# Shift and scale of the first modulation in two blocks of 512 channels, and ada rows issued from GpSimd, in a transformer layer on eight cores

## Chip, cores and metric

One Trainium2 chip, all 8 of its NeuronCores, each running the same program on its own tokens; nothing is exchanged between them. The metric is the device time in microseconds of the slowest core, as a median over runs.

## What is computed

One layer over 1024 latent tokens (16 rows by 64 columns) and 256 context tokens, all fp32. What matters here is how it begins:

```
mod = silu(c) @ ada_w + ada_b                      # 6 x 1024: sh1, s1, g1, sh2, s2, g2
h   = rmsnorm(x, norm1_g) * (1 + s1) + sh1         # the same for context with c_ctx
u_pool, q, k, v, gate_pool, gate_na = split(h @ w_in)
merged = sigmoid(gate_pool) * (pool(u_pool) @ w_branch_pool) + sigmoid(gate_na) * (attention(q, k, v) @ w_branch_na)
x  = x + g1 * (merged @ w_out)
x  = x + g2 * (relu(h2 @ w1) ** 2 @ w2),  h2 = rmsnorm(x, norm2_g) * (1 + s2) + sh2
```

The attention is over a neighbourhood of 8 x 16 positions with a bias and all context keys; `c` and `c_ctx` give two columns of modulation for latent and context tokens.

## The kernel before

**Tiling.** A core holds 640 tokens as columns (3 tiles of 128 latent tokens, of which the middle one is its own, and 2 tiles of context), and 1024 channels as 8 partition tiles `k` in `xT`. Every fp32 product is done as three fp32r matmuls on a high and a low part of each operand (`three`, lines 475 to 477): ScalarE (ACT) rounds to the high part, VectorE (DVE) subtracts to get the low part. Weights come as 112 "units" of 128 x 1024 (512 KB), each split in place in one of 13 ring slots: ACT writes `w_hi` (line 806), DVE `w_lo` (line 991), TensorE (PE) uses it, and a DMA refills the slot.

**Stages.** Start: the eight `xT` tiles are squared (ACT, line 815) and added up (DVE, line 1035), PE sums over partitions (line 543), DVE makes the reciprocal root and five diagonal matrices (line 1055), PE spreads them over the partitions (line 550), ACT copies the result to `rms_inv` (line 829). K: for each channel tile `k`, 5 token tiles by 3 matmuls with the units `U_K`. Then Q (8 tiles of 3 matmuls), V (two passes, tiles 0 and 1, then 2 to 4, units `U_V`), P (the pooling inputs, units `U_P`), eight attention heads with the 16 gate units `U_GP`, `U_GN` between their steps, branches, output and MLP.

**Shift and scale.** sh1 and s1 come from 16 tiles `ada_t` of 128 x 1024. In the kernel before, two tiles hold all 1024 input channels of shift and scale of one 128-channel output tile `k`. `t_high` (ACT, line 822) and `t_low` (DVE, line 1045) split them, `ada1(k)` (PE, lines 527, 528) multiplies them with four columns of `c`, 16 matmuls of 256 columns, `copy_row(k)` (DVE, line 1039) takes the row of 4 x 256 out of PSUM, `turn_ada1(k)` (PE, line 535) turns it into columns, `modulate(k)` (DVE, lines 1065, 1069) adds the bias and makes the gain. So `k` needs tiles 2k and 2k+1 alone. `h` follows: `normalise` (DVE, line 1058), shift and scale (ACT, line 835, two instructions), high part (DVE, line 1081), low part (DVE, line 1083). In the K loop PE runs `turn_ada1(k+1)` and `ada1(k+2)` ahead of the matmuls of `k`.

**Ada rows.** The other four parts (g1, sh2, s2, g2) come from 32 tiles `ada_r` through a ring of 4 slots; DVE adds each into `acc` with `sum_to` (lines 1005, 1011). 11 are summed in K, 8 between Q and P, 5 ahead of the first head (`sum_to(R_BEFORE_HEADS)`, line 1193), one with each head.

**Order.** All orders are written out by hand, engine by engine, and each engine takes its instructions in order. All loads are issued by SyncE (SP) in one queue: `xT` first (line 387), then `ada_t` (line 359), units (line 382) and ada rows (line 369) mixed; a row load waits until DVE has used the row four before it, and what stands behind it on SP waits too. GpSimd (POOL) does only the pooling windows (lines 446 to 459), once ACT has copied a group of P's output to `up` (line 892). Ahead of the heads DVE runs `split_to(U_GP + 1)`, `sum_to(24)`, `split_to(U_GP + 3)`, `soften(0)` (line 1182), and PE `gate_unit(0)`, `scores(0)`, `scores(1)` (lines 642, 643), `gate_unit(1)`.

## Time and profile before

| | us |
|---|---|
| median of 3 runs (lowest, highest) | 354.33 (352.33, 360.17) |
| the profiled execution | 352.03 |
| span of its slowest core, core 5 | 350.3 |
| spans of the eight cores | 342.7 to 350.3 |
| busy on core 5: PE, DVE, ACT, POOL | 309.1, 275.8, 196.5, 18.5 |

The span runs from the first to the last instruction of a core. Busy times of PE are modelled ends of pipelined matmuls, so starts and the distance between starts are read rather than durations. L475 is line 475 of the kernel before.

### The profile page before, as it was taken

The page shows a single profiled execution, that of the slowest core. Times are in us where ns is not written, and L with a number is a line of the kernel's source. Part 1 is how long each engine was busy: PE and PEld are TensorE (multiplying, and loading weights), DVE is VectorE, ACT ScalarE, POOL GpSimd, SP SyncE. Part 2 cuts the span into 40 slices and gives each one's busy share as a digit, 9 for nine tenths or more (in the row PEclk, how much of TensorE's full clock was granted, in tenths as well). Part 3 has the DMA queues.
Part 4 walks back from the last instruction along what each step waited for, and adds up shares of the span by engine and source line. Part 5 has one row for each costly group of instructions (what it writes and reads, how often), then busy time and mean ns, then how long its engine had stood idle before and what let it go on. Part 6 is the DMA issues. An engine that isn't in the chain of part 4 may idle for free.

```text
span 350.3 us, 3862 instructions; the slowest of 8 cores (342.7 to 350.3 us)
## 1 busy us (share of the span) xinstructions
PE 309.1 (88%) x1396; PEld 242.4 (69%) x1396; DVE 275.8 (79%) x393; ACT 196.5 (56%) x254; POOL 18.5 (5%) x32
## 2 busy tenths in 40 slices
PE   0189987997299999889999999999999999999995
PEld 0156765775188889867777886568788888887754
DVE  0678999979999835757667789885899977977882
ACT  3676644267306046156656586741978858767840
POOL 2000000000000000089100000000000000000000
PEclk9999999899778888868888888887689999999998
DMA  7999968699900698699999958819599999999911
GB/s 182 313 346 335 333 191 237 203 255 324 327 5 1 186 293 302 179 322 334 326 346 312 344 179 233 299 33 298 218 281 311 347 314 357 322 319 352 339 60 60
DMA packets 26230, 90.35 MB, mean 258 GB/s; under 512 B 3042, under 2 KB 4194, under 8 KB 26212
## 3 DMA queue, kind: packets, MB, share of 16 engines
...
q8 instruction: 11, 0.18, 0.2%
...
## 4 chain that ended last, share of the span: by engine, by line
PE 56%; DVE 25%; DMA 11%; ACT 3%; SPq 2%; issue 2%; DVEq 0%; ACTq 0%
PE ps L475 14%; PE ps L476 13%; PE ps L477 13%; DVE w_lo L991 9%; DMA raw<-in_units 8%; DVE acc L1011 4%; DMA ada_t<-in_ada_t 3%; PE ps L657 3%; PE ps L642 2%; DVE w_lo L1045 2%; DVE ada_lo L1045 2%; PE ps L650 2%; DVE xT L1058 1%; PE ps L739 1%; SPq L387 1%
## 5 line engine op out<-in xcount | busy, mean ns | idle before, releaser
L991 DVE TENSOR_TENSOR w_lo<-raw,w_hi 128x1024 fp32r<-128x1024 f32 x112 | 132.0, 1226 | 13.2 <-ACT w_hi L806 13.2
L806 ACT ACTIVATE w_hi<-raw 128x1024 fp32r<-128x1024 f32 x112 | 116.3, 1062 | 45.1 <-DMA raw<-in_units 44.4
L475 PE MATMUL ps<-w_hi,hi_h 128*128 128x512 f32 x88 | 38.2, 434 | 12.3 <-DVE w_lo L991 12.3
L1011 DVE SCALAR_TENSOR_TENSOR acc<-ada_r,c_silu,acc 128x1024 f32<-128x1024 f32 x30 | 38.4, 1279 | 3.8 <-DMA ada_r<-in_ada_r 2.9
L476 PE MATMUL ps<-w_hi,lo_h 128*128 128x512 f32 x88 | 37.2, 422 | 0.0
L477 PE MATMUL ps<-w_lo,hi_h 128*128 128x512 f32 x88 | 36.8, 418 | 0.0
L475 PEld LDWEIGHTS ps<-w_hi,hi_h 128*128 128x128 f32 x88 | 18.2, 207 | 18.3 <-DVE w_lo L991 13.8
L475 PE MATMUL ps<-w_hi,aT_hi 128*128 128x512 f32 x64 | 25.8, 403 | 1.7 <-DVE aT_lo L1301 1.0
L475 PE MATMUL ps<-w_hi,h_hi 128*128 128x512 f32 x64 | 26.9, 420 | 0.0
L477 PE MATMUL ps<-w_lo,h_hi 128*128 128x512 f32 x64 | 26.1, 408 | 0.0
L476 PE MATMUL ps<-w_hi,h_lo 128*128 128x512 f32 x64 | 26.1, 408 | 0.0
L476 PE MATMUL ps<-w_hi,aT_lo 128*128 128x512 f32 x64 | 25.0, 390 | 0.0
L477 PE MATMUL ps<-w_lo,aT_hi 128*128 128x512 f32 x64 | 25.0, 390 | 0.0
L835 ACT ACTIVATE xT<-xT,mod,gain 128x384 f32<-128x384 f32 (+1 forms) x16 | 9.7, 651 | 22.9 <-DVE gain L1069 22.9
L477 PEld LDWEIGHTS ps<-w_lo,hi_h 128*128 128x128 f32 x88 | 18.4, 209 | 4.0
L476 PEld LDWEIGHTS ps<-w_hi,lo_h 128*128 128x128 f32 x88 | 18.3, 208 | 3.5
L527 PE MATMUL ps<-w_hi,c_parts 128*4 128x256 f32 x64 | 18.2, 314 | 0.1
L543 PE MATMUL ps<-pack,xsum 128*128 128x1 f32 x10 | 2.3, 351 | 16.5 <-DVE xsum L1035 16.5
L475 PEld LDWEIGHTS ps<-w_hi,aT_hi 128*128 128x128 f32 x64 | 12.0, 188 | 6.8 <-DVE w_lo L991 2.7
L475 PE MATMUL ps<-w_hi,own_hi 128*128 128x512 f32 x32 | 15.7, 490 | 0.3 <-DVE w_lo L991 0.3
L475 PEld LDWEIGHTS ps<-w_hi,h_hi 128*128 128x128 f32 x64 | 12.9, 202 | 3.4 <-issue 0.9
L476 PEld LDWEIGHTS ps<-w_hi,h_lo 128*128 128x128 f32 x64 | 12.9, 201 | 2.8 <-issue 0.2
...
## 6 DMA issues: line engine op xcount, KB each, us to landing
raw<-in_units SPq DMA_DIRECT2D x112, 512.0 KB, 9.5
ada_r<-in_ada_r SPq DMA_DIRECT2D x32, 512.0 KB, 10.2
ada_t<-in_ada_t SPq DMA_DIRECT2D x8, 512.0 KB, 11.3
raw<-in_ada_t SPq DMA_DIRECT2D x8, 512.0 KB, 11.7
...
pack<-in_pack SPq DMA_DIRECT2D x1, 771.0 KB, 13.9
xn<-in_x SPq DMA_DIRECT2D x1, 512.0 KB, 9.7
```

What stands on the lines that cost most here:

```text
L475: mm(o, xh, wh, start=first, stop=False)
L476: mm(o, xl, wh, start=False, stop=False)
L477: return mm(o, xh, wl, start=False, stop=last)
L527: mm(o, c, ada_hi[n % ADA_RING][:, w], start=(4 * half + e == 0), stop=False)
L642: mm(bank[2 * n][:, HALF - LAT:HALF], qrT[r, j, :], kT[r, j, 0:LAT], start=True, stop=True)
L650: last = nc.tensor.transpose(flat[:, 4 * HALF + t * P:4 * HALF + (t + 1) * P], prob[:, h % 2, t * P:(t + 1) * P], ident[:, :])
L657: last = mm(bank[2 * (h % 2) + 1][:, CTX:CTX + HD], probT[:, h % 2, t * P:(t + 1) * P], v[:, t, h * HD:(h + 1) * HD], start=(t == 0), stop ...
L806: fn(w_hi[s][:], raw[s][:], ACT.Copy).then_inc(hi_done, 1)
L835: fn(xT[:, k, x], xT[:, k, x], ACT.Identity, bias=mod1[:, k, c:c + 1], scale=gain1[:, k, c:c + 1]).then_inc(h_full, 1)
L991: TT(w_lo[s][:], raw[s][:], w_hi[s][:].bitcast(F32), ALU.subtract).then_inc(lo_done, 1)
L1011: ins = STT(out=acc[:, m, :], in0=src, scalar=c_silu[:, k, 0:1], in1=acc[:, m, :], op0=ALU.mult, op1=ALU.add)
L1045: TT(ada_lo[n % T_RING][:], ada_t[n % T_RING][:], ada_hi[n % ADA_RING][:].bitcast(F32), ALU.subtract)\
```

## The change

The 16 `ada_t` tiles are cut in another way: tile `n` now holds one input channel tile (`n % 8`) and 512 output channels of shift and of scale, for block `n // 8`. So shift and scale of the first four `k` need the first eight tiles, those of the last four the last eight. PE does 4 matmuls of 512 columns for a tile in two banks. The two rows of 4 x 512 are taken out by DVE (shift) and ACT (scale), turned with 8 matmuls instead of 2, and `modulate` runs twice instead of eight times. All eight tiles of block 0 stand ahead of K; those of block 1 stand in K ahead of k = 1 (tiles 8 to 10), k = 2 (11 to 13) and k = 3 (14, 15), and the second turn ahead of k = 4.

Besides: the high part of `h` goes from DVE to ACT; the `xT` loads go from SP to ACT's queue; the ada row loads go from SP to GpSimd's queue, the first of them behind a wait for the 12th tile, 22 of the 32 ahead of the first pooling window, rows 22 and 23 behind that window, and one behind each of the others; only 4 rows are summed in K (before 11), one behind it, three between the rotations of K, and ten between the splits of P. `sum_to(24)` ahead of `split_to(U_GP + 3)` stays.

```diff
-R_WITH_K = (0, 0, 1, 1, 1, 2, 2, 4)
+BLOCK_T = KD
+KB_HALF = KD // 2
+R_IN_K, R_BEFORE_HEADS = 4, 24
+R_AFTER_T = 12
...
@@ sync
-        for n in range(KD):
-            sp.dma_start(xT[:, n, :], a["xT"][n]).then_inc(d_x[n], 16)
+        load_t(BLOCK_T)
+        load_unit(U_K)
+        load_t(4)
+        load_unit(U_K + 1)
+        load_t(4)
+        load_unit(U_K + 2)
+        load_unit(U_K + 3)
...
@@ gpsimd
+        pool.wait_ge(ada_t_used, R_AFTER_T)
+        load_r(22)
         pool.wait_ge(d_late, 16)
         for g in range(NG):
             pool_window(g)
+            load_r(24 + g)
+        load_r(ADA_R)
...
@@ tensor
+        def ada1(n):
+            b, kk = n // BLOCK_T, n % BLOCK_T
...
+            pe.wait_ge(t_lo_done, n + 1)
             for m in range(2):
+                o, w = bank[5 + b + m][0:4, :], slice(m * HALF, (m + 1) * HALF)
+                mm(o, c_parts[:, kk, :], ada_hi[n % ADA_RING][:, w], start=(kk == 0), stop=False)
+                last = mm(o, c_parts[:, kk, :], ada_lo[n % T_RING][:, w], start=False, stop=(kk == BLOCK_T - 1))
+            last.then_inc(ada_t_used, 1)
...
         def before_k(k):
-            if k + 1 < KD:
-                turn_ada1(k + 1)
-            if k + 2 < KD:
-                ada1(k + 2)
+            for n in ((), (8, 9, 10), (11, 12, 13), (14, 15))[k] if k < 4 else ():
+                ada1(n)
+            if k == 4:
+                turn_ada1(1)
...
@@ scalar
+        for n in range(KD):
+            act.dma_start(xT[:, n, :], a["xT"][n]).then_inc(d_x[n], 16)
...
+        def scale_row_out(b):
+            act.wait_ge(ada_t_used, BLOCK_T * (b + 1))
...
+            fn(mod_row[:, 1, :], bank[6 + b][0:4, :], ACT.Copy).then_inc(scale_row, 1)
...
+            act.wait_ge(h_full, 2 * k + 2)
+            fn(hi_h[:, k, :], xT[:, k, :], ACT.Copy).then_inc(h_hi_done, 1)
...
+        t_high(0, 2)
         act.wait_ge(ms_ready, 1)
...
         act.wait_ge(rb_ps, 1)
         fn(rms_inv[:, :], flat[:, 0:T], ACT.Copy).then_inc(rb_copied, 1)
+        t_high(4, 8)
+        scale_row_out(0)
+        split_to(U_K + 1)
+        hidden_in(0)
+        t_high(8, 11)
...
@@ vector
+        t_low(2, 6)
         dve.wait_ge(rb_copied, 1)
         normalise(0)
+        t_low(6, 8)
+        shift_row_out(0)
...
         for t in range(BLOCKS):
             if t:
                 split_to(U_V + 2 + t)
+                sum_to(R_IN_K + 2 + t)
...
-        sum_to(R_FIRST + 5)
-        split_to(U_P + 2)
-        sum_to(R_FIRST + 8)
-        split_to(U_GP)
+        for n in range(4):
+            sum_to(R_IN_K + 6 + 2 * n)
+            split_to(U_P + 1 + n)
+        sum_to(18)
```

**Where instructions stand.** The start of SP's queue before; `ada_t` and some `raw` buffers hold the tiles, `raw_74` the first K unit, `ada_r` rows:

```order
L384 DMA c_col<-in_c_col 128x16
L385 DMA pack<-in_pack 128x322
L387 DMA xT<-in_xT 128x640 x8
L389 DMA acc<-in_ada_row 1x2x1024 [waits acc_zero]
L359 DMA ada_t_113<-in_ada_t 128x1024
L359 DMA ada_t_114<-in_ada_t 128x1024
L359 DMA ada_t_115<-in_ada_t 128x1024
L359 DMA ada_t_116<-in_ada_t 128x1024
L382 DMA raw_74<-in_units 128x1024
```

and after the change (ACT's queue has the eight `xT` loads as its first instruction):

```order
L373 DMA c_col<-in_c_col 128x16
L374 DMA pack<-in_pack 128x322
L358 DMA ada_t_113<-in_ada_t 128x1024
L358 DMA ada_t_114<-in_ada_t 128x1024
L358 DMA ada_t_115<-in_ada_t 128x1024
L358 DMA ada_t_116<-in_ada_t 128x1024
L358 DMA raw_78<-in_ada_t 128x1024
L358 DMA raw_79<-in_ada_t 128x1024
```

The tile loads no longer stand behind the `xT` loads in one queue, but beside them in another.

ACT before, from the last square to the first shift and scale of `h` (`w_hi_104` to `107` take the high parts of the tiles):

```order
L815 ACTIVATE xsq<-xT 128x640 [waits xsum_done,d_x7]
L822 ACTIVATE w_hi_104<-ada_t_113 128x1024 [waits d_t0]
L822 ACTIVATE w_hi_105<-ada_t_114 128x1024 [waits d_t1]
L826 ACT_TABLE_LOAD
L826 ACTIVATE rt<-ms 128x5 [waits ms_ready]
L822 ACTIVATE w_hi_106<-ada_t_115 128x1024 [waits d_t2]
L822 ACTIVATE w_hi_107<-ada_t_116 128x1024 [waits d_t3]
L829 ACTIVATE rms_inv<-ps 128x640 [waits rb_ps]
L822 ACTIVATE w_hi_104<-raw_78 128x1024 [waits ada_t_used,d_t4]
L822 ACTIVATE w_hi_105<-raw_79 128x1024 [waits ada_t_used,d_t5]
L835 ACTIVATE xT<-xT,mod_54,gain_55 128x384 [waits gain_ready,xr_done]
```

and after, from the copy of `rms_inv` on:

```order
L846 ACTIVATE rms_inv<-ps 128x640 [waits rb_ps]
L824 ACTIVATE w_hi_104<-raw_78 128x1024 [waits ada_t_used,d_t4]
L824 ACTIVATE w_hi_105<-raw_79 128x1024 [waits ada_t_used,d_t5]
L824 ACTIVATE w_hi_106<-raw_80 128x1024 [waits ada_t_used,d_t6]
L824 ACTIVATE w_hi_107<-raw_81 128x1024 [waits ada_t_used,d_t7]
L830 ACTIVATE mod_row<-ps 4x512 [waits ada_t_used]
L806 ACTIVATE w_hi_100<-raw_74 128x1024 [waits d_w0]
L836 ACTIVATE xT<-xT,mod_54,gain_55 128x384 [waits gain_ready,xr_done]
L836 ACTIVATE xT<-xT,mod_54,gain_55 128x256
L839 ACTIVATE hi_h<-xT 128x640 [waits h_full]
L824 ACTIVATE w_hi_104<-ada_t_113 128x1024 [waits ada_t_used,d_t0]
```

Four tiles and a row stand behind the copy and ahead of the first `h`, where two tiles stood, and a tile of block 1 follows.

GpSimd after the change, from its last row load ahead of the windows (`up`, `win`, `dT` are the pooling buffers); before, it had no loads:

```order
L428 DMA ada_r_68<-in_ada_r 128x1024 [waits ada_r_used]
L438 ISA
L438 TENSOR_TENSOR up_148<-up_148,pack 128x4 [waits u_copied,d_late]
L438 TENSOR_TENSOR up_148<-up_148,pack 128x4
L441 TENSOR_TENSOR win_153<-up_148 128x16x15 [waits p_own]
L448 TENSOR_TENSOR win_153<-win_153,pack 128x16x8 [waits p_own]
L451 TENSOR_TENSOR dT<-win_153,up_148 128x128 [waits p_own]
L428 DMA ada_r_69<-in_ada_r 128x1024 [waits ada_r_used,d_ready]
L428 DMA ada_r_70<-in_ada_r 128x1024 [waits ada_r_used]
```

The loads of rows 22 and 23 stand behind the first window, which waits for `u_copied`.

## Rows read from the trace of the kernel before

**Rows 1.** PE's waits from 20 to 150 us: total, times, longest
```profile
PE ps L475 <- DVE w_lo L991: 12.3, 5, 6.7
```
**Rows 2.** Timeline of DVE in the K loop: start, us, engine, line, operation
```profile
45.86 1.22 DVE L991 TENSOR_TENSOR w_lo<-raw,w_hi 128x1024 fp32r<-128x1024 f32 x1
46.99 0.82 DVE L1058 TENSOR_TENSOR xT<-xT,rms_inv 128x640 f32<-128x640 f32 x1
...
48.00 0.41 DVE L1039 COPY mod_row<-ps 4x256 f32<-4x256 f32 x1
48.34 2.34 DVE L1045 TENSOR_TENSOR ada_lo<-ada_t,w_hi 128x1024 fp32r<-128x1024 f32 x2
50.60 1.27 DVE L1011 SCALAR_TENSOR_TENSOR acc<-ada_r,c_silu,acc 128x1024 f32<-128x1024 f32 x1
51.80 0.47 DVE L1081 CAST hi_h<-xT 128x640 fp32r<-128x640 f32 x1
52.31 0.83 DVE L1083 TENSOR_TENSOR lo_h<-xT,hi_h 128x640 fp32r<-128x640 f32 x1
```
**Rows 3.** Timeline of PE from the start to V
```profile
16.54 2.27 PE L543 MATMUL ps<-pack,xsum 128*128 128x1 f32 x10 [16.54 <-DVE xsum L1035]
...
21.77 2.50 PE L550 MATMUL ps<-diag,pack 128*128 128x128 f32 x10 [1.04 <-DVE diag L1055]
...
33.93 0.46 PE L475 MATMUL ps<-w_hi,hi_h 128*128 128x512 f32 x1
...
50.74 0.60 PE L535 MATMUL ps<-pack,mod_row 4*128 4x2 f32 x4
...
61.57 0.71 PE L475 MATMUL ps<-w_hi,hi_h 128*128 128x512 f32 x1 [2.18 <-DVE w_lo L991]
...
83.12 0.50 PE L475 MATMUL ps<-w_hi,hi_h 128*128 128x512 f32 x1 [2.09 <-DVE w_lo L991]
...
95.59 0.79 PE L475 MATMUL ps<-w_hi,hi_h 128*128 128x512 f32 x1 [6.70 <-DVE w_lo L991]
```
**Rows 4.** All engines from 10 to 20 us: last the clock, DMA share and GB/s
```profile
10.00:20.00 10.00, 3.40 (x16) 2.93 (x17) 7.34 (x9) 7.00 (x8) 0.00 (x0) 1.00 1.00 321
```
**Rows 5.** Timeline of ACT, first and last square, copy, first shift and scale
```profile
6.54 0.74 ACT L815 ACTIVATE xsum<-xT 128x640 f32<-128x640 f32 x1 [3.92 <-DMA xT<-in_xT]
...
14.80 0.74 ACT L815 ACTIVATE xsq<-xT 128x640 f32<-128x640 f32 x1 [0.21 <-DMA xT<-in_xT]
...
24.31 0.70 ACT L829 ACTIVATE rms_inv<-ps 128x640 f32<-128x640 f32 x1 [1.51 <-PE ps L550]
...
27.98 1.21 ACT L835 ACTIVATE xT<-xT,mod,gain 128x384 f32<-128x384 f32 x2 [0.42 <-DVE gain L1069]
```
**Rows 6.** Timeline of DVE behind K: head sums, and the last V unit's low part
```profile
86.39 3.05 DVE L1102 TENSOR_REDUCE ssq<-sq 128x8 f32<-128x512 f32 x5
...
103.49 1.22 DVE L991 TENSOR_TENSOR w_lo<-raw,w_hi 128x1024 fp32r<-128x1024 f32 x1
```
**Rows 7.** Timelines of SP, ACT, POOL, PE and DVE between P and the heads
```profile
132.45 8.57 SPq L369 DMA_DIRECT2D ada_r<-in_ada_r  x2
...
148.71 1.30 ACT L892 ACTIVATE up<-ps 128x256 f32<-128x256 f32 x4
...
151.51 0.48 POOL L459 TENSOR_TENSOR dT<-win,up 128x128 f32<-128x128 f32 x1
...
150.15 1.51 PE L642 MATMUL ps<-kT,qrT 64*128 64x384 f32 x4 [2.28 <-ACT up L892]
...
152.49 0.42 DVE L1181 TENSOR_REDUCE cmax<-ps 128x1 f32<-128x256 f32 x1 [2.42 <-PE ps L643]
```
**Rows 8.** DMA issues of the page: KB each, median us to landing
```profile
ada_r<-in_ada_r SPq DMA_DIRECT2D x32, 512.0 KB, 10.2
...
x_out<-ytmp SPq DMA_DIRECT2D x2, 256.0 KB, 2.0
```
**Rows 9.** The chain that ended last, shares of the span by line
```profile
PE ps L475 14%; PE ps L476 13%; PE ps L477 13%; DVE w_lo L991 9%; DMA raw<-in_units 8%; DVE acc L1011 4%; DMA ada_t<-in_ada_t 3%; PE ps L657 3%; PE ps L642 2%; DVE w_lo L1045 2%; DVE ada_lo L1045 2%; PE ps L650 2%; DVE xT L1058 1%; PE ps L739 1%; SPq L387 1%
```

More of the change, by code:

```diff
@@ L350, in _ @@
     def _(sp):
[L351 removed]
+        next_t = 0
         def load_t(count):
@@ L437, in _, with load_r @@
             G.memset(acc[:, m, :], 0.0).then_inc(acc_zero, 1)
+        next_r = 0
+        def load_r(end):
+            nonlocal next_r
+            for n in range(next_r, end):
+                if n >= ADA_RING:
+                    pool.wait_ge(ada_r_used, n - ADA_RING + 1)
+                pool.dma_start(ada_r[n % ADA_RING][:], a["ada_r"][n]).then_inc(d_r[n % ADA_RING], 16)
+            next_r = end
         def pool_window(g):
@@ L545, in _ @@
         pe.wait_ge(c_lo_done, 1)
-        ada1(0, (0,))
+        ada1(0)
+        ada1(1)
         for t in range(NT):
@@ L815, in _, with t_high @@
             fn(xsq[:, k % 2, :] if k else xsum[:, :], xT[:, k, :], ACT.Square).then_inc(sq_done, 1)
-        def t_high(k):
-            for n in (2 * k, 2 * k + 1):
+        def t_high(first, last):
+            for n in range(first, last):
                 act.wait_ge(d_t[n % T_RING], 16 * (n // T_RING + 1))
@@ L1072, in _, with by_block, modulate @@
-        t_low(1)
-        copy_row(0)
+        def by_block(x):
+            return x.rearrange("p (m k) c -> p m k c", k=KD)
+        def modulate(b):
+            ks = slice(KB_HALF * b, KB_HALF * (b + 1))
+            dve.wait_ge(mod1_ps, b + 1)
+            for m in range(2):
+                c = 2 * KB_HALF * m
+                own.done(TT(by_block(mod1)[:, m, ks], bank[5 + b][:, c:c + 2 * KB_HALF].rearrange("p (k c) -> p k c", c=2),
+                            ada_b[:, 0:16].rearrange("p (m k) -> p m k", k=KD)[:, m, ks].unsqueeze(2)
+                            .to_broadcast([P, KB_HALF, 2]), ALU.add))
+            own.wait()
+            STT(out=gain1[:, ks, :], in0=by_block(mod1)[:, 1, ks], scalar=1.0,
+                in1=norm_g[:, 0, ks].unsqueeze(2).to_broadcast([P, KB_HALF, 2]), op0=ALU.add, op1=ALU.mult)\
+                .then_inc(gain_ready, 1)
@@ L1084, in _ @@
+        normalise(3)
+        t_low(8, 9)
+        hidden_low(0)
+        t_low(9, 11)
+        normalise(4)
+        hidden_low(1)
+        split_to(U_K + 2)
+        t_low(11, 14)
+        hidden_low(2)
+        normalise(5)
+        t_low(14, 16)
+        hidden_low(3)
+        shift_row_out(1)
+        normalise(6)
+        normalise(7)
+        modulate(1)
+        for k in range(4, KD):
             if k % 2 == 0:
                 split_to(U_K + k // 2 + 1)
-            sum_to(R_SUMMED[k][0])
@@ L1087, in _ @@
-            if k + 1 < KD:
-                normalise(k + 1)
-                modulate(k + 1)
-            if k + 2 < KD:
-                copy_row(k + 2)
-            if k + 3 < KD:
-                t_low(k + 3)
-            sum_to(R_SUMMED[k][1])
-        sum_to(sum(R_WITH_K))
+            hidden_low(k)
+            sum_to(k - 3)
         split_to(U_V)
@@ L1120, in rotate @@
             return TT(x, x, tmp, ALU.add)
+        sum_to(R_IN_K + 1)
         for t in range(NT):
```

133 lines of the change are left out of this document (51 added, 82 removed).

## The prediction, made before the changed kernel was run

> **What bounds the kernel now.** I read the chain that ended last first [rows 9]: PE's matmuls lead, but DVE's splits (9%) and row sums (4%) are on it, and both have a place in K. PE's waits between 20 and 150 us [rows 1] say how much that costs PE directly: 12.3 us in 5 waits, all for `w_lo`, the longest 6.7. The timelines place them [rows 3]: 2.18 us ahead of 61.57, 2.09 ahead of 83.12 (the first Q matmul), 6.70 ahead of 95.59 (the first V matmul). K's first matmul is at 33.93, K's last ends at 83.12 - 2.09 = 81.0. From K's first to V's first matmul pass 61.7 us. DVE is full in that loop: one k with a row [rows 2] has, by starts, 1.1 for half the k (a unit), 0.74, 0.4, 2.3, 1.2, 0.4 and 0.8, some 6 to 7 us, while PE needs 15 matmuls at 0.229 = 3.4, a turn of 0.6 and two tiles of 1.9, so 5.9. Both engines are close to each other. After V's start PE runs dense to the end of P, so a shift of V's start goes on to P. The start is a chain of another kind: the last `xT` tile is squared at 14.80 and K begins 19.1 us later [rows 3, 5].
>
> **Term 1, the loads of x.** Between 10 and 20 us the 16 DMA engines are busy at a share of 1.00 with 321 GB/s, from one queue [rows 4]. A second queue adds nothing to that; it only decides whose bytes go first. Before, x (8 x 320 KB) had the engines to itself: squares at 6.54 to 14.80, 1.18 us each [rows 5]. Now eight tiles of 512 KB (one for each x) are issued on SP at the same time. Lower bound: x keeps its pace and only gains the 0.9 us by which it is issued earlier, last square at 13.9. Upper bound: x and tiles share row by row, so that an x lands with a tile: 832 KB at 321 to 345 GB/s, 2.4 to 2.6 us each; the first at about 5, the last at 22.5. With engines already full I take the upper end, 22.5, call it X.
>
> The Trainium skill says the same of several issuing engines (DMA: Bandwidth & Descriptors, "Issuing engines are not separate DMA queues"): their DMAs run on the same 16 engines and interleave, and only issue time is saved. Its "Queues, rings and completion order" says that an engine takes turns between queues, packet by packet. By that rule X is 22.5; by a rule of first issued, first served it would be some 14. No row of this trace has two busy queues.
>
> **Term 2, from X to K's first matmul.** Walk: last square and add 1.7, PE's sums 2.3 (X+4.0) [rows 3], two tiles on PE (before: half of two tiles' work) at 0.43 a matmul, to X+7.4; the five diagonal products stand behind them and take up to 2.5 (X+9.6); copy 0.7 (X+10.3) [rows 5]. ACT then has four tile splits at 1.05 (X+14.5); DVE may not normalise before its low part of tile 5, so tiles 4, 5, normalise, 6, 7 end at X+16.8 [rows 2]. PE's last tile 0.9 (17.7); the two rows out 0.7 on DVE and ACT side by side (4 x 256 took 0.41) (18.5); the turn has 8 products where 2 took 0.54 to the next start, 2.2 (20.7); three small DVE instructions 0.6; shift and scale 1.2 [rows 5]; high part on ACT 0.75 (no row has it; ACT's squares of the same size are the nearest, and the DVE cast of 0.47 [rows 2] is the other end). DVE has a tile of block 1 (tile 8, whose high part stands behind h's on ACT) ahead of `hidden_low(0)`: 1.05 + 1.2, then 0.8. K begins at X+26.4 = 48.9, where it was at 33.9: **+15.0** (+6.4 with x at its old pace).
>
> **Term 3, from K's first to V's first matmul.** DVE loses 8 casts (about 4 us), 8 row copies for 2, 8 modulations for 2, and 7 of 11 row sums (8.4 us) [rows 2]; what is left (8 low parts, 3 units, 5 normalisations, 8 tiles, 4 rows) is 28 us in K, ACT's share about the same, so PE is the bound: 120 matmuls at 0.229 = 27.5, eight tiles at 4 x 0.229 = 7.3, the second turn 2.2. New is a wait at k = 4: the turn cannot start before k = 3 is done on PE (it stands behind it in order), and then modulate 0.6, shift and scale 1.2, high part 0.75, low part 0.8 and 0.3 of semaphores are exposed, 3.6 with PE idle. Sum 40.6. PE's clock adds: behind the idle 2.18 us at 61.57 matmuls start 0.43 apart, half speed, the lower of its two levels (1.2 and 2.4 GHz), until 65.3, 9 of them, 1.8 us lost; behind 6.70 at 95.59 the same [rows 3]. The new idle times ahead of K (some 5 us) and at k = 4 will each cost that, of which the row at 61.57 was inside the old 61.7: 3.6. K's end is 44.2 behind its start. Behind it the Q units are already split (the SP wait for the 16th tile now ends before k = 3), so Q doesn't wait; the squares start at once, and what the trace shows from the first head sum to V (86.39 to 95.59 = 9.2) [rows 3, 6] comes with 0.6 for the first square and a semaphore: 9.9 from K's end to V instead of 14.6. Together 54.1 against 61.7: **-7.6**.
>
> **Term 4, V.** Two row sums (2.5) now stand ahead of rotation 1, and the low part of V's last unit behind it. It ended at 104.7, V's start + 9.1 [rows 6]; now +11.6. PE needs it after 36 matmuls, 9 of them slow, + 10.0: **+1.6** (0 to 2.5).
>
> **Term 5, P to the heads.** Before, SP held units behind row loads (132.45, 8.57 us for two issues) and PE waited 2.28 us for `up`; PE's P ended at 147.9 - 1.6 for one gate unit = 146.2, call it E, and `soften(0)` began at 152.49 = E+6.3 [rows 7]. Now unit loads come early, so `up` is copied from E+0.4, the first window ends about 2.9 later (151.99 against 149.1) [rows 7], and only then GpSimd issues rows 22 and 23, for which DVE waits in `sum_to(24)`. Queued behind it on DVE are the low parts of gate units 1 and 2 and `soften(0)`, and PE waits for both. Landing of a row: between 2.0 us and 10.2 us [rows 8]; engines are little used then (the unit loads behind a bias load wait for `soften(0)`), so the nearest is the first x, issued at about 1.6 and used at 6.54 [rows 5], 4.9. So row 22 at E+8.2, row 23 1.6 later, a sum 1.2, two splits 2.3: `soften(0)` at E+13.3, **+7.0** (+3.7 to +12.3). What follows in heads, branches and MLP is unchanged and shifts with it.
>
> A price for such loads from the Trainium skill (same page, "Anatomy of one DMA — SWDGE (gpsimd) path"): fixed 2.0 us plus bytes at 436 GB/s, so an estimate of 3.2 us for 512 KB. By it term 5 would be +5.3; no row here has a load from GpSimd.
>
> **Sum.** 15.0 - 7.6 + 1.6 + 7.0 = +16.0 us. The profiled execution had 352.03 with a span of 350.3, so 368.0 with a span of 366.3. The median of the three runs shown is 354.33, 2.3 above the profiled one; I stay with the profiled base.
>
> **Rivals.** *x keeps its pace.* For it: x is issued first on its queue. Against: full engines. X = 13.9, term 2 becomes +6.4, total +7.4: 359.4. *The waits are cheap.* Rows land in 2.0 us (term 5 +3.7) and the clock does not fall at K's start and at k = 4 (term 3 -11.2): +9.1, 361.1. *Faster: loads free of each other.* Place: SP's queue behind V. DMA of units is 8% of the chain [rows 9], 28 us, some of it because SP stood in row loads [rows 7]. If a third of it (9.3) comes back in P, heads and MLP, and x keeps its pace, rows land in 2.0 us and the clock holds (6.4 - 11.2 + 1.6 + 3.7 = +0.5), then 343.2. It decides from the point where heads run faster than the 7 us each that they take now. Against: the ring of 13 slots lets nothing be banked over long stretches. *The change does not do what it says:* K stays bound by DVE because tiles and h parts wait for each other across ACT; term 3 near 0: 375.6.
>
> **How the numbers follow.** Chances: forecast 0.48, x at its pace 0.17, cheap waits 0.18, faster rival 0.08, DVE still the bound 0.09. What a measurement of this kernel can tell from no change is about 2%, 7 us: slower means above about 361 against the median shown. The forecast and the last case are slower nearly whole (0.55), cheap waits and x at its pace each about half (0.19 together, as they lie at the bound); within 2%: 0.18; faster 0.08. Slower 0.74. The range leaves out the faster rival and the top: 355 to 375.
>
> **What would show each step.** Last square at about 22 (term 1), K's first matmul near 49 (2), no `w_lo` wait within K but one wait of 3 to 4 us with `h` at k = 4, none ahead of Q, V about 54 us behind K's start (3), DVE waiting for the landing of an ada row behind the first window, `soften(0)` 13 us behind P's end (5). The forecast is wrong if the last square stays at 15, if K begins before 42, or if rows 22 and 23 are there when P ends.

## The result, and the profile after

The changed kernel took 378.06 us (median of 4; 376.72 to 382.94) beside 353.93 us of the kernel before (median of 4): 1.070 times the time of before, interval 1.068 to 1.073. Measured again on two chips, it took 377.16 (1.048, 1.041 to 1.056) and 367.90 us (1.037, 1.032 to 1.043); intervals are at 95%. Medians are over all executions; ratios leave out the slow ones, in which one die (cores 0 to 3, or 4 to 7) lagged behind the other at a lower clock or the time stood well above the fastest. The profiled execution below had 376.72 with a span of 374.8 on core 4. It is set beside the prediction and beside the profile of the 367.90 us measurement, called `after_third`; starts in us:

| | before | predicted | after | after_third |
|---|---|---|---|---|
| last square of x (X) | 14.80 | 22.5 | 26.07 | 25.24 |
| K's first matmul | 33.93 | 48.9 | 51.45 | 51.05 |
| V's first matmul | 95.59 | 103.0 | 107.00 | 105.87 |
| P's end (E) | 146.1 | 155.1 | 159.0 | 154.0 |
| `soften(0)` | 152.49 | 168.4 | 173.47 | 171.25 |
| end of the span | 350.3 | 366.3 | 374.8 | 367.3 |

**The start.** From 10 to 20 us the DMA engines are as full as in [rows 4], with 329 GB/s:

```profile
10.00:20.00 10.00, 0.00 (x0) 0.00 (x0) 2.48 (x3) 2.54 (x4) 0.00 (x0) 1.00 1.01 329
```

Timeline of ACT (start, us, engine, line, operation, and in brackets the idle time before it with what ended it), the answer to [rows 5]:

```profile
0.74 4.89 ACTq L810 DMA_DIRECT2D xT<-in_xT  x8
...
12.33 0.74 ACT L817 ACTIVATE xsq<-xT 128x640 f32<-128x640 f32 x1 [3.88 <-DMA xT<-in_xT]
...
26.07 0.74 ACT L817 ACTIVATE xsq<-xT 128x640 f32<-128x640 f32 x1 [3.00 <-DMA xT<-in_xT]
...
34.92 0.70 ACT L846 ACTIVATE rms_inv<-ps 128x640 f32<-128x640 f32 x1 [2.51 <-PE ps L548]
35.52 3.89 ACT L824 ACTIVATE w_hi<-raw 128x1024 fp32r<-128x1024 f32 x4
```

The first x is issued 0.9 us ahead of the first tile (0.74 and 1.64), and still the tiles of x come 2.75 us apart (12.33 to 26.07 in five steps) where they came 1.18 apart. ACT waits for each of these six.

**PE to V** (answer to [rows 3]):

```profile
27.80 2.27 PE L540 MATMUL ps<-pack,xsum 128*128 128x1 f32 x10 [27.80 <-DVE xsum L1057]
...
51.45 0.77 PE L471 MATMUL ps<-w_hi,hi_h 128*128 128x512 f32 x1 [5.62 <-DVE lo_h L1101]
...
79.57 0.76 PE L471 MATMUL ps<-w_hi,hi_h 128*128 128x512 f32 x1 [3.54 <-DVE lo_h L1101]
...
107.00 0.79 PE L471 MATMUL ps<-w_hi,hi_h 128*128 128x512 f32 x1 [3.57 <-DVE w_lo L1013]
```

PE waits for `h` at K's start and at k = 4, and nowhere for a weight between K's start and V. At k = 4, DVE and then ACT show the chain behind the second turn:

```profile
76.07 0.24 DVE L1091 TENSOR_TENSOR mod<-ps,pack 128x8 f32<-128x8 f32 x2 [3.16 <-PE ps L533]
...
78.60 0.82 DVE L1101 TENSOR_TENSOR lo_h<-xT,hi_h 128x640 fp32r<-128x640 f32 x1 [0.96 <-ACT hi_h L839]
```
```profile
76.60 1.20 ACT L836 ACTIVATE xT<-xT,mod,gain 128x384 f32<-128x384 f32 x2 [4.30 <-DVE gain L1095]
77.83 0.74 ACT L839 ACTIVATE hi_h<-xT 128x640 fp32r<-128x640 f32 x1
```

**P to the heads** (answer to [rows 7]): POOL, DVE and PE.

```profile
159.74 0.35 POOL L438 TENSOR_TENSOR up<-up,pack 128x4 f32<-128x4 f32 x2 [4.84 <-ACT up L914]
...
162.09 1.12 POOL L428 DMA_DIRECT2D ada_r<-in_ada_r  x2 [0.30 <-POOL dT L451]
```
```profile
156.34 1.28 DVE L1033 SCALAR_TENSOR_TENSOR acc<-ada_r,c_silu,acc 128x1024 f32<-128x1024 f32 x1 [1.12 <-DMA ada_r<-in_ada_r]
...
161.96 1.28 DVE L1033 SCALAR_TENSOR_TENSOR acc<-ada_r,c_silu,acc 128x1024 f32<-128x1024 f32 x1 [2.65 <-DMA ada_r<-in_ada_r]
164.32 1.62 DVE L1033 SCALAR_TENSOR_TENSOR acc<-ada_r,c_silu,acc 128x1024 f32<-128x1024 f32 x1 [1.08 <-DMA ada_r<-in_ada_r]
167.87 2.81 DVE L1033 SCALAR_TENSOR_TENSOR acc<-ada_r,c_silu,acc 128x1024 f32<-128x1024 f32 x2 [1.93 <-DMA ada_r<-in_ada_r]
170.60 2.94 DVE L1013 TENSOR_TENSOR w_lo<-raw,w_hi 128x1024 fp32r<-128x1024 f32 x2
173.47 0.41 DVE L1220 TENSOR_REDUCE cmax<-ps 128x1 f32<-128x256 f32 x1
```
```profile
172.20 0.79 PE L471 MATMUL ps<-w_hi,own_hi 128*128 128x512 f32 x1 [9.91 <-DVE w_lo L1013]
```

The sums shown are those of rows 18, 20, 21, and 22 with 23. DVE waits for one row after another, and PE 9.91 us for the low part that stands behind them. Of the 14.5 us from P's end at 159.0 to `soften(0)`, 5.7 are such waits of DVE (2.65, 1.08 and 1.93); the rest are the sums themselves (5.9) and the two splits (2.9). Two ends of the page (DMA issues, answer to [rows 8], and the chain, to [rows 9]):

```profile
ada_r<-in_ada_r POOLq DMA_DIRECT2D x32, 512.0 KB, 8.1
...
xT<-in_xT ACTq DMA_DIRECT2D x8, 320.0 KB, 13.8
```
```profile
PE ps L471 19%; PE ps L473 18%; PE ps L472 18%; DMA xT<-in_xT 6%; DVE w_lo L1013 3%; PE ps L657 3%; DMA raw<-in_units 2%; PE ps L650 2%; PE ps L522 2%; PE ps L642 2%; PE ps L523 2%; DMA ada_r<-in_ada_r 2%; PE ps L620 1%; PE ps L619 1%; PE ps L618 1%
```

PE's matmuls had 40% of the chain (14, 13, 13) and have 55% now. Part of that is the clock. The windows from 80 to 150 us (clock third from the end), core 2 of after, and then of `after_third`:

```profile
80.00:150.00 70.00, 66.43 (x280) 55.98 (x279) 55.98 (x90) 30.20 (x46) 7.99 (x16) 0.78 0.69 214
```
```profile
80.00:150.00 70.00, 63.75 (x309) 53.81 (x308) 57.58 (x91) 32.33 (x48) 8.49 (x17) 0.94 0.74 226
```

Same program and same stretch: 280 matmuls at 0.78 of the clock, 309 at 0.94. The windows from 280 to 320 us, of core 5 of before, core 4 of after and core 2 of `after_third`:

```profile
280.00:320.00 40.00, 39.18 (x182) 32.28 (x180) 31.62 (x31) 28.75 (x32) 0.00 (x0) 1.00 1.00 330
```
```profile
280.00:320.00 40.00, 40.00 (x162) 33.60 (x161) 34.66 (x35) 29.34 (x33) 0.00 (x0) 0.81 0.97 320
```
```profile
280.00:320.00 40.00, 40.00 (x187) 33.27 (x186) 36.65 (x38) 30.18 (x34) 0.00 (x0) 1.00 1.00 329
```

Late in the span before and `after_third` have the full clock and after has 0.81 of it, with 162 matmuls where they have 182 and 187.

### The profile page after: what moved, and what is told of

Read it like the earlier page. It is cut to its first block, busy times and chain, and to the rows that moved or that the text cites. A ratio compares the mean times of both kernels' runs of the same rounds, so it can differ in the third digit from the quotient of the medians.

```text
span 374.8 us, 3720 instructions; the slowest of 8 cores (371.3 to 374.8 us)
## 1 busy us (share of the span) xinstructions
PE 315.8 (84%) x1332; PEld 248.7 (66%) x1332; DVE 269.9 (72%) x369; ACT 200.1 (53%) x264; POOL 36.8 (10%) x64
## 4 chain that ended last, share of the span: by engine, by line
PE 75%; DMA 10%; DVE 9%; ACT 3%; issue 1%; ACTq 1%; POOL 0%; POOLq 0%; DVEq 0%
PE ps L471 19%; PE ps L473 18%; PE ps L472 18%; DMA xT<-in_xT 6%; DVE w_lo L1013 3%; PE ps L657 3%; DMA raw<-in_units 2%; PE ps L650 2%; PE ps L522 2%; PE ps L642 2%; PE ps L523 2%; DMA ada_r<-in_ada_r 2%; PE ps L620 1%; PE ps L619 1%; PE ps L618 1%
## 5 line engine op out<-in xcount | busy, mean ns | idle before, releaser
L806 ACT ACTIVATE w_hi<-raw 128x1024 fp32r<-128x1024 f32 x112 | 113.6, 1057 | 16.9 <-DMA raw<-in_units 16.5
L471 PE MATMUL ps<-w_hi,hi_h 128*128 128x512 f32 x88 | 40.1, 455 | 12.7 <-DVE lo_h L1101 9.2
L473 PE MATMUL ps<-w_lo,hi_h 128*128 128x512 f32 x88 | 39.1, 444 | 0.0
L428 POOL DMA_DIRECT2D ada_r<-in_ada_r x32 | 17.3, 541 | 163.8 <-DVE acc L1033 89.7
L471 PE MATMUL ps<-w_hi,aT_hi 128*128 128x512 f32 x64 | 27.8, 435 | 0.0
L473 PE MATMUL ps<-w_lo,aT_hi 128*128 128x512 f32 x64 | 27.8, 434 | 0.0
L472 PE MATMUL ps<-w_hi,aT_lo 128*128 128x512 f32 x64 | 27.7, 433 | 0.0
L540 PEld LDWEIGHTS ps<-pack,xsum 128*128 128x128 f32 x10 | 2.2, 330 | 27.8 <-issue 27.8
L1057 DVE TENSOR_TENSOR xsum<-xsum,xsq 128x640 f32<-128x640 f32 x7 | 5.8, 826 | 14.1 <-ACT xsq L817 14.1
L473 PEld LDWEIGHTS ps<-w_lo,aT_hi 128*128 128x128 f32 x64 | 14.0, 219 | 2.8
## 6 DMA issues: line engine op xcount, KB each, us to landing
xT<-in_xT ACTq DMA_DIRECT2D x8, 320.0 KB, 13.8
```

The costliest lines, as they stand in the source:

```text
L428: pool.dma_start(ada_r[n % ADA_RING][:], a["ada_r"][n]).then_inc(d_r[n % ADA_RING], 16)
L471: mm(o, xh, wh, start=first, stop=False)
L472: mm(o, xl, wh, start=False, stop=False)
L473: return mm(o, xh, wl, start=False, stop=last)
L806: fn(w_hi[s][:], raw[s][:], ACT.Copy).then_inc(hi_done, 1)
```

## The experiments

Names that begin with a_ are the changed kernel with an edit, with b_ the kernel before with one part of the change. K to V is from K's first to V's first matmul; rest is from `soften(0)` to the end of the span. Kernels that stand in one table or are compared as of one chip were measured together. Ratios are to the kernel before on the same chip.

### x back on SP's queue, and rows later

`a_x_sp`:

```diff
@@ sync, behind pack
+        for n in range(KD):
+            sp.dma_start(xT[:, n, :], a["xT"][n]).then_inc(d_x[n], 16)
@@ scalar
-        for n in range(KD):
-            act.dma_start(xT[:, n, :], a["xT"][n]).then_inc(d_x[n], 16)
```

> The changed kernel with its eight x loads back on SP's queue, ahead of the tiles; nothing else. Theory (x and tiles share full DMA engines): the last square falls back from 26.1 us to about 15, and since block 0 still needs eight tiles (7.0 MB at 330 GB/s, in by about 25), K's first matmul comes at about 40 to 41 instead of 51.4, so the time is about 366 (376.7 profiled minus 10 to 11). Rival (the start is limited by the total of bytes, or by the chain behind the last square, so that order does not matter): last square at 15 but K's first matmul still at 48 or later, time 373 or more.

`a_r_late` (and `a_both`, which has both edits):

```diff
-R_IN_K, R_BEFORE_HEADS = 4, 24
+R_IN_K, R_BEFORE_HEADS = 4, 20
@@ vector, with head h
-            sum_to(R_BEFORE_HEADS + h + 1)
+            sum_to(R_BEFORE_HEADS + 3 * (h + 1) // 2)
```

> The changed kernel with 20 instead of 24 rows summed ahead of the heads (the other 12 are spread over the eight heads, 1 or 2 each), so nothing ahead of the first head waits for rows loaded behind a pooling window. Theory (term 5: the wait for rows 20 to 23 stands ahead of the splits of gate units 1 and 2 and of soften(0)): soften(0) at about 3.5 us behind the end of P instead of 14.5, time 366 to 368. Rival (the heads are bound by DMA, so an earlier first head only waits later, or the two extra rows on DVE in a head cost it): the gain in the heads is given back, time above 372.

> Both edits together: x loads on SP ahead of the tiles, and 20 rows ahead of the heads. If the two costs are independent terms of one sum, the savings add: about 376.7 - 10.5 - 10 = 356, within 1% of the kernel before. If both moved the same wait, or the clock takes part of it, above 361.

`b_x_act` is the kernel before with x on ACT's queue:

> The kernel before with only its eight x loads moved from SP's to ACT's queue. Theory (two busy queues share the engines): last square at 22 to 26 us instead of 14.8, K's first matmul as much later (42 to 45), time +8 to +11, about 361 to 364. Rival (the late x of the changed kernel came from its eight tiles ahead of everything, not from the queue): last square within 2 us of 14.8, time unchanged.

| | us, median | ratio (interval) | X | K start | K to V | `soften(0)` | rest |
|---|---|---|---|---|---|---|---|
| a_x_sp | 357.89 | 1.007 (1.003 to 1.011) | 14.76 | 42.02 | 54.6 | 161.87 | 194.6 |
| a_r_late | 365.09 | 1.028 (1.020 to 1.037) | 25.77 | 51.09 | 54.4 | 161.78 | 201.2 |
| a_both | 354.84 | 1.004 (0.998 to 1.010) | 15.13 | 42.07 | 54.6 | 150.39 | 201.9 |
| b_x_act | 356.33 | 1.002 (0.994 to 1.009) | 21.62 | 38.00 | 61.6 | 154.37 | 197.7 |

In the changed kernel the queue of x alone costs 10.3 us (a_r_late against a_both, same chip), 9.0 of it at K's start, and these go through to the end. a_x_sp took 8 us less than the 366 expected; that figure started from 376.7 at a clock of 0.82 to 0.84, and the profile of a_x_sp has 0.93 to 0.95. In the kernel before the same edit puts X 6.8 us later, K's start 4.1, and the time 0.2%, where 8 to 11 us were expected. That the time did not follow is no sign that the 4.1 us were free: from V to P's end its profiled core took 45.9 us at a mean clock of 0.951, that of before 50.5 at 0.887. The last square of a_x_sp (in a group of three), and of b_x_act:

```profile
13.15 2.42 ACT L817 ACTIVATE xsq<-xT 128x640 f32<-128x640 f32 x3 [0.57 <-DMA xT<-in_xT]
```
```profile
21.62 0.74 ACT L815 ACTIVATE xsq<-xT 128x640 f32<-128x640 f32 x1 [2.24 <-DMA xT<-in_xT]
```

The rows are another matter. a_both begins its heads 11.5 us before a_x_sp and ends 3.0 us before it: rest grows from 194.6 to 201.9. `soften(0)` came 7.0 us behind P's end in a_r_late, not 3.5. A head with two rows on DVE takes 9.2 us from `soften` to `soften` (165.08 to 174.32) where those with one row take 6.6 to 7.8. So what is moved out from ahead of the heads is paid back in good part: the four sums that DVE no longer does there (5.1 us at 1.28 each) it does in the heads.

### Sharing or ACT's own queue (a_x_alone)

```diff
@@ sync, behind pack, ahead of the first tile
+        sp.wait_ge(d_x[KD - 1], 16)
```

> The changed kernel with one wait more: SP issues the first ada_t tile only when the last xT tile has landed; xT stays on ACT's queue. Theory (sharing: the tiles take half of the DMA engines' turns from xT): with the engines to itself the last square starts at 13 to 15 us instead of 26.07, tiles start about 12 us later than in the changed kernel, and K's first matmul is at 42 to 46, against 51.45. Rival (ACT's own queue is slower, in landing or because its squares stand behind its issues): the last square stays at 20 or later, and K starts later than 51.

```profile
15.20 0.74 ACT L818 ACTIVATE xsq<-xT 128x640 f32<-128x640 f32 x1 [0.19 <-DVE xsum L1058]
```

x comes from ACT's queue at its old pace when no tile is in flight; the last square waits for DVE, not for x. K starts at 44.75, the kernel takes 363.36 us, 4.5 less than `after_third` on the same chip, although every tile is issued later. So it is sharing. This is what the Trainium skill states (DMA: Bandwidth & Descriptors, "Queues, rings and completion order"): an engine goes round the queues that have work and takes a packet from each; by that rule whoever is issued first gains nothing once the second queue has begun, and 26.07 against 15.20 agrees.

### The changed kernel twice more, and rows late beside it

`after_again` and `after_third` are the changed kernel measured again, each on another chip; which chip the first measurement was on is not on record. `a_r_late2` (as `a_r_late`) was measured beside `after_third`.

> The changed kernel as it is, once more beside other variants on the same chip. In its first trace all cores had a granted clock of 0.82 to 0.84, while four variants run together later had 0.93 to 0.97. Theory (the low clock goes with the chip or the moment, not with the order of the instructions): clock here above 0.92, K, V and soften(0) at the same places within 1.5 us of the first trace, and the part behind soften(0) shorter by 5 to 7 us (201.3 then), so about 370. Rival (the changed order itself costs the clock): clock again 0.83 and 376 to 378.

> The changed kernel once more, beside three variants of it on the same chip. Open is why it had a granted clock of 0.81 on all eight cores from about 80 us to the end in both calls so far, while a_r_late, which is the same program up to the end of P, had 0.93 to 0.97 on a third. Theory A (that clock belongs to the chip or the moment, not to the order of the work): here this kernel and a_r_late2 show the same clock up to P's end, whichever it is; if it is full, this kernel takes 365 to 370 us, since K to soften(0) shrinks from 122.0 us towards 118. Theory B (the order after P, that is the wait of 9.9 us ahead of the heads and what follows, changes the clock of the heads): the clock differs only from 160 us on. Theory C (chance in each execution): clocks differ between executions of one kernel as much as between the two.

> Same kernel as a_r_late (only rows up to 20 are needed ahead of the heads). Theory A: clock up to P's end as in after_third; time 10 to 13 us below after_third, as soften(0) comes 10 to 12 us earlier and the heads give 0 to 1 back. Theory B: the same up to P's end, but the heads at a higher clock than in after_third, so 12 to 16 us below. Rival (part of the 10 us between a_r_late and the first runs of the changed kernel was the chip's): 6 to 9 us below.

after_again repeated the first run: 377.16 us, and 0.82 to 0.83 of the clock on all eight cores in two of its four executions; in the other two one pair of cores had 0.95 (cores 0 and 1) or 0.90 to 0.91 (2 and 3) beside six at 0.82 to 0.83. Its expectation of a clock above 0.92 falls, its rival holds there. after_third took 367.90 at 0.93 to 0.95, a_r_late2 364.27 at 0.93 to 0.96. So the program alone does not fix that clock, and what theory A says of this chip holds. But the chip alone does not either, as theory A would have it: on the chip of after_again, a_x_sp_gap had 0.89 to 0.96 and b_hi_act 0.91 to 0.97 in their profiles. What decides stays open.

a_r_late2 began its heads 9.9 us before after_third and took only 3.6 us less, below every figure expected. Where the rest goes: from `soften(0)` to the last `soften` 50.0 us instead of 47.6, and behind it 151.0 instead of 148.4. Window of after_third from 260 to 320 us:

```profile
260.00:320.00 60.00, 60.00 (x280) 49.64 (x280) 54.50 (x68) 46.04 (x57) 0.00 (x0) 0.97 0.97 316
```

There PE has no idle time, and the DMA engines are nearly full at 316 GB/s. The longest waits for units on the chain that ended last, behind 280 us, in after_third and then in a_r_late2 (start, us, what):

```profile
326.31 15.20 DMA raw<-in_units
```
```profile
292.53 11.38 DMA raw<-in_units
327.94 14.24 DMA raw<-in_units
```

In a_r_late2 the chain goes once more through the load of a unit, for 11.38 us: there the loads set the time, and not PE. That what is saved earlier counts only as far as it lets units be fetched earlier is argued from this, and no run isolates it.

### Rows 22 and 23 ahead of the first window (a_x_sp_r24)

```diff
@@ gpsimd (x as in a_x_sp)
-        load_r(22)
+        load_r(24)
```

> xT back on SP's queue ahead of the tiles, and rows 22 and 23 issued ahead of the first pooling window instead of behind it; all 24 rows are still needed before split_to(26) and soften(0). Theory (the window holds the two rows back): soften(0) starts 3 to 6 us earlier after the end of P than in a_x_sp, where it was 15.7 us, so 10 to 12.5, and the time is 3 to 6 us below a_x_sp's 357.9, about 353. Rival (the ring of four slots and the landing of a row, about 8 us, set the pace: DVE frees a slot only once it has summed the row before, and four rows in flight land every 2 to 3 us): soften(0) at least 14 us behind P's end, time 356 to 359.

362.48 us (ratio 1.014, 1.000 to 1.028), and `soften(0)` 16.9 us behind P's end, against 15.7 in a_x_sp on another chip. The rival holds for the wait; the median time lies above both ranges. POOL, then DVE:

```profile
148.30 0.53 POOL L430 DMA_DIRECT2D ada_r<-in_ada_r  x1 [2.80 <-DVE acc L1033]
151.53 0.53 POOL L430 DMA_DIRECT2D ada_r<-in_ada_r  x1 [2.71 <-DVE acc L1033]
```
```profile
149.96 1.28 DVE L1033 SCALAR_TENSOR_TENSOR acc<-ada_r,c_silu,acc 128x1024 f32<-128x1024 f32 x1 [1.95 <-DMA ada_r<-in_ada_r]
153.61 1.28 DVE L1033 SCALAR_TENSOR_TENSOR acc<-ada_r,c_silu,acc 128x1024 f32<-128x1024 f32 x1 [2.37 <-DMA ada_r<-in_ada_r]
155.97 2.90 DVE L1033 SCALAR_TENSOR_TENSOR acc<-ada_r,c_silu,acc 128x1024 f32<-128x1024 f32 x2 [1.08 <-DMA ada_r<-in_ada_r]
159.08 1.28 DVE L1033 SCALAR_TENSOR_TENSOR acc<-ada_r,c_silu,acc 128x1024 f32<-128x1024 f32 x1 [0.21 <-DMA ada_r<-in_ada_r]
```

Both rows are issued ahead of the window now, each as soon as DVE frees a slot, and DVE waits for nearly every row. It is the four slots and the landing that set the pace, about 3 us a row while units fill SP's queue. The test says less of the changed kernel than it seems: in a_x_sp the window held row 22 back for only 1.1 us, in after for 4.5 (its slot was free at 157.62, it was issued at 162.09). There too DVE lost at most the 1.93 us that it waited for it.

### The rows' queue alone (b_r_pool, b_r_pool2)

The kernel before, with its row loads taken from SP and put on GpSimd, sums where they were:

```diff
@@ sync
-            load_r(R_WITH_K[k])
...
@@ gpsimd
+        pool.wait_ge(ada_t_used, 2)
+        load_r(24)
         pool.wait_ge(d_late, 16)
         for g in range(NG):
             pool_window(g)
+            load_r(25 + g)
+        load_r(ADA_R)
```

> The kernel before with only its ada rows issued from GpSimd instead of SP (24 of them ahead of the first pooling window, as soon as the two first tiles are used, then one behind each window); x on SP, all sums where they were. Theory (two queues take turns on the DMA engines, so that a row costs 3 us in a stretch in which units fill the other queue, and the four ring slots give no more than four rows ahead): DVE waits for rows ahead of soften(0), which starts 9 to 14 us behind the end of P where it was 6.4, and the kernel takes 356 to 362 us against 353 to 356 of before. Rival 1 (rows that no longer hold back SP only help): soften(0) at most 6.4 us behind P's end and 348 to 353 us. Rival 2 (cost in K: 11 rows compete with the tiles there): K's first to V's first matmul 65 us or more where it was 61.7.

> The kernel before with only its ada rows issued from GpSimd, in more rounds. Theory (the queue by itself is no loss; rows that no longer stand between units on SP free a little): soften(0) 3.5 to 5 us behind P's end, K to V 61 to 62.5 us, ratio 0.985 to 1.0. Rival (the rows' queue costs what the first expectation said, and the run that showed less was chance): soften(0) 9 us or more behind P's end, ratio 1.01 or more.

351.95 us beside 355.73, then 351.36 beside 355.67; both without a ratio, since their executions differ too much in the clock. `soften(0)` came 4.1 and 3.7 us behind P's end (6.4 before), K to V 61.7 and 61.6. My theory falls, rival 1 holds. DVE in b_r_pool has two short waits for rows between V and `soften(0)`, 2.24 us at 121.83 and the one shown:

```profile
140.42 5.44 DVE L1008 SCALAR_TENSOR_TENSOR acc<-ada_r,c_silu,acc 128x1024 f32<-128x1024 f32 x4
147.80 1.28 DVE L1008 SCALAR_TENSOR_TENSOR acc<-ada_r,c_silu,acc 128x1024 f32<-128x1024 f32 x1 [1.94 <-DMA ada_r<-in_ada_r]
```

Its queue is that of the changed kernel, its sums are not: b_r_pool has summed 11 rows in K and sums 4 in one go at 114.14, behind the rotations of V, without a wait (5.45 us), so 9 of the 24 are left for the time beside P. The changed order has summed 8 by then and has 16 left.

### The gap at k = 4 (a_x_sp_gap, a_gap_late)

Tiles 8 to 11 ahead of k = 1, 12 to 15 ahead of k = 2, the second turn ahead of k = 3 (ACT and DVE follow); a_gap_late has the late rows too. The edit on PE, to a_x_sp:

```diff
-            for n in ((), (8, 9, 10), (11, 12, 13), (14, 15))[k] if k < 4 else ():
+            for n in ((), (8, 9, 10, 11), (12, 13, 14, 15))[k] if k < 3 else ():
                 ada1(n)
-            if k == 4:
+            if k == 3:
                 turn_ada1(1)
```

> The variant with x loads on SP, and block 1 earlier: tiles 8 to 11 ahead of k = 1, 12 to 15 ahead of k = 2, the second turn ahead of k = 3 instead of k = 4. Theory (term 3: 3.5 us idle at k = 4 for modulate, shift and scale, high and low part, and the slow matmuls behind it): the wait at k = 4 goes, K's first to V's first matmul falls from 54.6 to 49 to 51.5, time 3 to 5 us below that variant's 358, about 354. Rival (PE then waits for the low parts of the fourth tile of each batch, which ACT and DVE deliver one after the other): the wait only moves to k = 1 or 2, K to V above 53.

> The changed order with x on SP's queue, the tiles of block 1 ahead of k = 1 and k = 2, the second turn ahead of k = 3, and only 20 rows needed ahead of the heads (three for each two heads then). Theory (savings add up: a_both took 354.8, and the gap at k = 4 was worth 6 us in K to V): K to V 48.5 to 50 us, soften(0) at 143 to 146 us, time 348 to 351. Rival (what is won ahead of the heads is given back, since the last 90 us run with full DMA engines, unit by unit): soften(0) at 143 to 146 us, but the rest 204 to 208 us instead of 202, time 351 to 354.

PE's waits from 35 to 100 us in a_x_sp_gap (total, times, longest), where a_x_sp has 9.2 in 2 for `lo_h`:

```profile
PE ps L473 <- DVE lo_h L1100: 5.6, 1, 5.6
PE ps L473 <- DVE w_lo L1012: 4.4, 1, 4.4
```

The wait at k = 4 is gone (the 5.6 us are those ahead of K's first matmul, the 4.4 those ahead of V), and K to V is 48.5 (54.6 in a_x_sp). The time of a_x_sp_gap is unclear (360.74, ratio 0.97 to 1.05). a_gap_late took 352.63, ratio 0.989 (0.984 to 0.993), a_both 1.004 (0.998 to 1.010): some 1.5%, 5 us. The two were on different chips, each compared with the kernel before there. K to V was 50.8 in a_gap_late on core 0, whose clock was 0.88 from 60 to 80 us, and 48.7 on core 6 of the same execution, where it was 1.00: the 2 us go with the clock. `soften(0)` came at 149.58, not at 143 to 146, and the time is above the 348 to 351 expected.

### The high part of h on ACT (b_hi_act, b_hi_act2, b_hi_row), and the best version

```diff
@@ scalar
+            act.wait_ge(h_full, 2 * k + 2)
+            fn(hi_h[:, k, :], xT[:, k, :], ACT.Copy).then_inc(h_hi_done, 1)
@@ vector
-            dve.wait_ge(h_full, 2 * k + 2)
-            V.tensor_copy(hi_h[:, k, :], xT[:, k, :]).then_inc(h_hi_done, 1)
```

> The kernel before with only the high part of h moved from DVE to ACT. Theory (K is bound by DVE in the kernel before, 0.45 us of cast in each of 8 k, but PE needs 5.9 of each 6 to 7 us): DVE is relieved of 3.6 us, ACT's copy of 0.74 us takes the place of a cast of 0.45 in each chain, so K's first to V's first matmul falls from 61.7 by 1 to 3 us, time -1 to -3. Rival (the chain shift and scale, high, low, then modulate of the next k is what binds, and it becomes longer by 0.3 a step): K to V unchanged or up to 2 us longer.

> The kernel before with only the high part of h moved from DVE to ACT, once more, in more rounds and beside b_hi_row. Theory (K is bound by DVE; 8 casts of 0.47 us leave it, and half of that comes back as the wait for ACT): K's first to V's first matmul 59 to 60 us as in the first run (61.7 before), time 0.97 to 0.985 of before. Rival (the first run's 0.977 was chance): 0.99 to 1.01.

> As b_hi_act2, and the eight row copies (0.41 us each) from DVE to ACT too. Theory (DVE still bounds K in b_hi_act2): K to V 3 us shorter again, 56 to 57.5 us, and the time 1 to 3 us below b_hi_act2. Rival (PE bounds K by now, 15 matmuls, two tiles and a turn for each k, 5.9 us): K to V within 1 us of b_hi_act2 and no difference in time; a copy that stands behind a tile split on ACT could even delay the turn and cost 1 us.

b_hi_act: 351.29 us, 0.977 (0.971 to 0.982), K to V 59.5. On another chip 352.18, 0.991 (0.987 to 0.994), K to V 59.5 again, rest 202.0: K to V is the theory's, the ratio is the rival's, and which of the two ratios is nearer the truth stays open. b_hi_row 355.43, 0.997 (0.993 to 1.002), K to V 61.0 on core 6, whose clock was 0.81 from 60 to 80 us, and 60.0 on cores 0 and 4 of the same execution, where it was 1.00. The expectation that DVE alone still bounds K falls with it: with the row copies off DVE, K to V at the full clock became no shorter but 0.5 us longer, within the 1 us that the rival names. Whether PE is the bound then or the copies are late behind ACT's tile splits was not told apart. `b_hi_r_pool` joins b_hi_act and b_r_pool:

> The kernel before with two parts of the change: ada rows issued from GpSimd and the high part of h on ACT. Theory (the parts add up, K to V 59.5 us and soften(0) 4 us behind P's end): ratio 0.975 to 0.99, time 347 to 351. Rival (what is won ahead of the heads is given back in the last 90 us, where the DMA engines are full): soften(0) at 147 to 149 us and a rest of 203 to 205 us, ratio 0.99 to 1.0.

348.83 us beside 355.67, 0.982 (0.975 to 0.989). The profiled execution: K 33.34, V 92.82, P's end 144.65, `soften(0)` 148.30. The theory holds: K to V 59.5, `soften(0)` 3.7 us behind P's end. This is faster than both kernels. One more mix, `best1` (the gap edit, tiles earlier on ACT, more rows summed behind K and in V), was an attempt to beat before with the new order:

> A version made from the readings so far: x loads on SP, block 1 earlier as in the variant before, high and low part of tiles 4 and 5 ahead of the copy of rms_inv, the low part of h ahead of tile 8, rows 22 and 23 loaded ahead of the first window, and three rows more summed behind K in the time in which DVE waits for the squares. Theory: K's first matmul at 38 (42.0 without), V's at 87 to 88, soften(0) at 142 to 145, time 341 to 345, faster than the kernel before by 2.5 to 3.5%. Rival (row loads through a ring of four land too slowly for ten rows in P, whatever stands ahead): soften(0) above 150, time above 349.

Its four executions took 350.32 to 358.27 (median 356.99), too far apart for a ratio, and none near 345. K began at 37.81 as expected, V at 90.66 instead of 87 to 88, `soften(0)` at 150.69 instead of 142 to 145, so the rival's signs hold. It does show `soften(0)` 9.7 us behind P's end, with three rows more summed ahead of P and rows 22 and 23 ahead of the window, against 14.5 after.

## Why the prediction was right or wrong

The direction and the order of events up to V were right. The time was 10 us too low in two of three measurements. The predicted span of 366.3 is 8.5 us below that of after, and by the terms this is (with rounding) +3.6 in term 1, -1.0 in term 2, +1.5 in term 3, -0.1 in term 4, +1.2 in term 5 and +3.4 behind `soften(0)`. So two steps failed: the size of term 1, and the assumption that what follows `soften(0)` is unchanged.

- **Term 1** (last square of x). The mechanism was right, the size was not: 22.5 was the upper bound and 26.07 came. The step "an x lands with a tile", 2.4 to 2.6 us each from 5 us on, was short twice: the third x was squared at 12.33, not at about 10, and the five steps from there took 2.75 on average. In b_x_act, whose tiles were issued from 3.37 us on instead of 1.64, X was 21.62.
- **Term 2** (X + 26.4): X + 25.4. The five diagonal products took less than I gave (1.6 us for 2.5), so the copy began at X + 8.9 for 9.6.
- **Term 3** (54.1 for K to V): 55.6 at the low clock, 54.8 in after_third. The wait at k = 4 was 3.54 for 3.6, none for `w_lo` in K and none ahead of Q, as said. I had missed that this wait can be had for a few moved instructions: it and the clock that it costs were worth 6.1 us of K to V in a_x_sp_gap at the full clock.
- **Term 4** (V + 1.6). V to P's end was 50.5 before, 52.0 after and 48.2 in after_third; the clock moves it by more than the term.
- **Term 5** (`soften(0)` at E + 13.3): 14.5 and 17.2. The sequence foretold is in the trace: window, two issues at E + 3.1, DVE on row 22 at E + 8.9. But the reason given, that the window holds rows 22 and 23 back, is a small part of the cost: DVE waits 1.93 us for row 22, behind 2.65 and 1.08 for rows 20 and 21, which no window held, and without the window nothing is gained in a_x_sp_r24. Nor is it the queue (b_r_pool). What the runs leave, argued and not shown, is that 16 rows remain for P, through four slots, beside units at full DMA engines (share 0.99 to 1.01 from 140 to 160 us); best1 and a_r_late, which leave fewer, both come to `soften(0)` sooner, but no run changed their number alone with all 24 still needed. And a price that the prediction left at its face value is largely paid back: taking 9.9 to 11.5 us of it away won 3.0 to 3.6, with four sums moved into the heads.
- **"What follows in heads, branches and MLP is unchanged and shifts with it"** is the other step that failed: it took 201.3 us where 197.9 were carried over. In it is the assumption that PE keeps the clock of the profiled execution of before (0.89 to 0.93), whose core 5 had 1.00 from 280 to 320 us. In after the mean was 0.82 to 0.84, and 0.81 in that stretch. Against after_third that is 3.8 us from V to P's end and 5.2 behind `soften(0)` (201.3 against 196.1), less 2.7 that the rows then wait less. Why the clock was low in two of three measurements stays open. At the clock of after_third the median, 367.90, lies on the forecast of 368.0, and partly by chance: the start came 2.2 us later than predicted, the wait for rows was 3.9 longer, and V to P (3.9 below the predicted 52.1) and the rest (1.8 below 197.9) were shorter.

Of the rivals, x at its old pace (359.4) is a_x_sp's case, 357.89. Cheap waits (361.1) and loads free of each other (343.2) did not come: rows took 8.1 us (median) to land instead of 2.0, x did not keep its pace, and PE started at half speed at K's start and at k = 4 (matmuls 0.43 us apart behind 51.45). The last rival, K still bound by DVE, has the time nearest to the measured one, 375.6, and by luck: its mark, K to V near the old 61.7, was 55.6.

The Trainium skill says of the clock (TensorE: Matmul & The Clock Gate, "Seeing it yourself") that a peak-current limiter takes the whole die to 13/16 once three cores of it run dense matmuls. The 0.81 of after from 280 to 320 us is that figure. The condition agrees with after and not with after_third, where the cores ran the same matmuls at 1.00 in that stretch. That the whole die goes together agrees with the trace of before, where from 120 to 140 us cores 4 to 7 had 0.81 and cores 0 to 3 had 1.00, and from 280 to 300 us it was the other way round; it does not agree with b_hi_r_pool, where cores 4 and 5 had 0.90 and 0.89, and 6 and 7 had 0.98 and 0.96.
